# Attention norm in a two-layer hybrid backbone: root on a quarter of the columns, then through DRAM to all partitions

### What does this kernel compute?

```python
def diff_attention(q1, q2, k1, k2, v, lam):
    scale = ATTN_QK_DIM ** -0.5
    s1 = jnp.einsum('bhqd,bhkd->bhqk', q1, k1, ...) * scale
    s2 = jnp.einsum('bhqd,bhkd->bhqk', q2, k2, ...) * scale
    p = jax.nn.softmax(s1, axis=-1) - lam * jax.nn.softmax(s2, axis=-1)
    return jnp.einsum('bhqk,bhkv->bhqv', p.astype(v.dtype), v)

def rms_norm(x, g):
    y = x * lax.rsqrt(jnp.mean(x * x, axis=-1, keepdims=True) + EPS)
    return y * g

# in each of two layers: 2048 latent tokens and 256 context tokens, 4 heads,
# q and k of width 64, v of width 128
o_lat = blocked_diff_attention(rope(q1l), rope(q2l), k1_all, k2_all, v_all, lam)
o = rms_norm(o_attn, subln_g) * (1.0 - lam_init)   # over the 128 columns of a head
# then Fourier mixing and a convolution of 31 taps over other columns of the projection,
# one output projection, and a SwiGLU feed-forward part
```

### What was edited?

The sum is made for 128 tokens in each of four groups of 32 partitions, in four matmuls over a quarter of the columns, where one matmul put all 512 on every partition. Ln and Exp so run over 128 columns. SyncE then writes one partition of each group to DRAM and reads all 512 values back to every partition, and the last product waits for that. The four places, in steps after TAKE, go from 11, 15, 17, 19 to 9, 12, 14, 21.

```diff
-SCALE_AT, NORM_AT, ROOT_AT, LAST_AT = 11, 15, 17, 19
+SCALE_AT, NORM_AT, ROOT_AT, LAST_AT = 9, 12, 14, 21
...
+    rs_d = nc.dram_tensor("rs", [2, 4, 128], F32).ap()
...
-    lnb = AV(TA + 12288, (512,), F32)
+    lnb = AV(TA + 12288, (128,), F32)
+    rsq = [AV(TA + 12800 + i * 512, (128,), F32) for i in range(2)]
...  # NORM, TensorE
-                e.matmul(u.ap, lhsT=ones_bf, rhs=sqb[n_tile(l, tn) % 2], start=True, stop=True).then_inc(u.filled, 1)
+                for g in range(4):
+                    ins = e.matmul(u.ap[32 * g:32 * g + 32, 0:128], lhsT=ones_bf[:, 0:32], rhs=sqb[n_tile(l, tn) % 2][:, 128 * g:128 * g + 128], start=True, stop=True, tile_position=(0, 32 * g))
+                ins.then_inc(u.filled, 1)
...  # ROOT, ScalarE
-                    e.activation(out=lnb, in_=u.ap, func=AF.Ln, scale=1.0 / 128, bias=epsT[:, 0:1]).then_inc(u.emptied, 1)
+                    e.activation(out=lnb, in_=u.ap[:, 0:128], func=AF.Ln, scale=1.0 / 128, bias=epsT[:, 0:1]).then_inc(u.emptied, 1)
                     w.wait_ge(u.emptied, u.after)
-                    if n_t:
-                        w.wait_ge(d_att.sem, d_att.after(n_t - 1))
-                    e.activation(out=rsb.rearrange("p a b -> p (a b)"), in_=lnb, func=AF.Exp, scale=-0.5).then_inc(*a_rs.one())
+                    if n_t >= 2:
+                        w.wait_ge(st_rs.sem, st_rs.after(n_t - 2))
+                    e.activation(out=rsq[n_t % 2], in_=lnb, func=AF.Exp, scale=-0.5).then_inc(*a_rs.one())
...  # LAST, VectorE
-                    w.wait_ge(a_rs.sem, a_rs.after(n_t))
+                    w.wait_ge(ld_rs.sem, ld_rs.after(n_t))
...  # SyncE, in the order of the same list
+                if what == "ROOT":
+                    n_t = n_tile(l, arg)
+                    w.wait_ge(a_rs.sem, a_rs.after(n_t))
+                    if n_t >= 2:
+                        w.wait_ge(ld_rs.sem, ld_rs.after(n_t - 2))
+                    e.dma_start(out=rs_d[n_t % 2], in_=rsq[n_t % 2][0:128:32, :]).then_inc(*st_rs.one())
+                    w.wait_ge(st_rs.sem, st_rs.after(n_t))
+                    if n_t:
+                        w.wait_ge(d_att.sem, d_att.after(n_t - 1))
+                    e.dma_start(out=rsb.rearrange("p a b -> p (a b)"), in_=rs_d[n_t % 2].rearrange("g q -> (g q)").partition_broadcast(128)).then_inc(*ld_rs.one())
```

More of the change, by code:

```diff
@@ L404, in build_program @@
     a_lam, a_silu_c, a_square, a_shift = signal("a_lam"), signal("a_silu_c"), signal("a_square"), signal("a_shift")
+    st_rs, ld_rs = signal("st_rs", 16), signal("ld_rs", 16)
     a_rs, a_convsq, a_convsil, a_convrs = signal("a_rs"), signal("a_convsq"), signal("a_convsil"), signal("a_convrs")
```

### What does the profiler show before the change?

One profiled execution on the slowest core, in us unless ns is written; L12 is line 12 of the kernel. 1 busy time (PEld: TensorE's weight loads), 2 busy tenths in 40 slices (PEclk: granted clock), 3 DMA queues, 4 the chain that ended last, 5 costly groups with the idle time before them and its releaser, 6 DMA issues.

```text
span 2601.6 us, 38872 instructions; the slowest of 8 cores (2576.3 to 2601.6 us)
## 1 busy us (share of the span) xinstructions
PE 2218.8 (85%) x14180; PEld 957.7 (37%) x14180; DVE 1301.3 (50%) x1767; ACT 1090.0 (42%) x1356; POOL 159.9 (6%) x175
## 2 busy tenths in 40 slices
PE   1888689898667999999993889999977789999995
PEld 1334223232423455455441334222224334444441
DVE  1443478787334344344452444877852434444446
ACT  2353578787344211111113445999963421111113
POOL 2221100000000000000002121000000000000000
PEclk9999799999788999999997999999987899999997
DMA  9400665451252320330129102000112331133103
GB/s 172 102 36 14 106 95 100 76 91 47 64 113 81 49 35 15 49 49 1 25 98 188 65 31 34 34 26 26 34 72 57 121 49 27 23 49 49 25 1 129
DMA packets 98969, 160.01 MB, mean 62 GB/s; under 512 B 4312, under 2 KB 74464, under 8 KB 96352
## 3 DMA queue, kind: packets, MB, share of 16 engines
q0 software_dynamic: 77456, 73.93, 19.9%
q1 hardware_dynamic: 21328, 83.59, 9.5%
HBM read 213.47 MB, written 17.97 MB: 89 GB/s over the span
## 4 chain that ended last, share of the span: by engine, by line
PE 74%; ACT 8%; DMA 6%; DVE 5%; issue 5%; POOL 1%; ACTq 0%; DVEq 0%; SPq 0%; POOLq 0%
PE ps L827 24%; PE ps L843 12%; PE ps L620 9%; PE ps L606 5%; PE ps L805 4%; PE ps L559 4%; DMA arena<-w_ada 3%; PE ps L634 2%; PE ps L588 2%; ACT arena L875 2%; PE ps L571 2%; PE ps L519 2%; DMA arena<-rcp 2%; ACT arena L966 2%; DMA rcp<-arena 1%
## 5 line engine op out<-in xcount | busy, mean ns | idle before, releaser
L827 PE MATMUL ps<-arena 128*128 128x512 bf16 (+1 forms) x3168 | 659.6, 369 | 3.2 <-ACT arena L1081 3.2
L966 ACT ACTIVATE arena<-ps 128x1024 bf16<-128x1024 f32 x580 | 561.4, 1023 | 95.2 <-PE ps L606 93.0
L1081 ACT ACTIVATE arena<-ps 128x512 f32<-128x512 f32 (+1 forms) x198 | 113.2, 573 | 818.7 <-PE ps L827 818.7
L827 PEld LDWEIGHTS ps<-arena 128*128 128x128 bf16 x3168 | 311.2, 98 | 343.7 <-issue 10.6
L1335 DVE TENSOR_TENSOR arena<-ps,arena 128x512 bf16<-128x512 f32 (+1 forms) x198 | 130.7, 661 | 495.2 <-PE ps L827 488.9
L620 PE MATMUL ps<-arena 128*128 128x512 bf16 x1160 | 349.8, 388 | 7.4 <-DVE arena L1243 6.9
L843 PE MATMUL ps<-arena 128*128 128x512 bf16 (+1 forms) x1584 | 339.3, 369 | 12.1 <-DVE arena L1346 10.8
L1346 DVE SCALAR_TENSOR_TENSOR arena<-ps,s_modT,arena 128x512 f32<-128x512 f32 (+1 forms) x432 | 302.8, 719 | 43.9 <-PE ps L843 15.5
L1237 DVE SCALAR_TENSOR_TENSOR arena<-arena,s_vT 128x1024 f32<-128x1024 bf16 (+1 forms) x300 | 317.3, 1117 | 0.2 <-issue 0.2
L606 PE MATMUL ps<-arena 64*128 64x256 bf16 x2320 | 229.7, 277 | 37.2 <-ACT arena L966 34.0
L843 PEld LDWEIGHTS ps<-arena 128*128 128x128 bf16 x1584 | 152.9, 98 | 189.3 <-issue 28.9
(11 more groups left out here) (109 smaller groups left out, 1587.6 us busy)
## 6 DMA issues: line engine op xcount, KB each, us to landing
arena<-w_ffn POOLq DMA_DIRECT2D x30, 1024.0 KB, 18.4
arena<-w_ada POOLq DMA_DIRECT2D x24, 1024.0 KB, 9.8
arena<-rcp SPq DMA_DIRECT2D x34, 512.0 KB, 3.9
arena<-xT SPq DMA_DIRECT2D x8, 2048.0 KB, 9.2
arena<-xs SPq DMA_DIRECT2D x8, 2048.0 KB, 8.0
arena<-w_in POOLq DMA_DIRECT2D x18, 512.0 KB, 48.6
arena<-dft SPq DMA_DIRECT2D x10, 871.2 KB, 11.2
xs<-arena SPq DMA_DIRECT2D x4, 2048.0 KB, 6.9
```

What stands on the lines that cost most here:

```text
L827: ins = e.matmul(u.ap[:, 0:W], lhsT=wb[:, k, jj * 128:(jj + 1) * 128], rhs=h2T[:, k, t0:t0 + W], start=(k == 0), stop=(k == KD - 1))
L966: e.activation(out=Ebufs[n_s % NE], in_=ps.pair(u.bank), func=AF.Exp, scale=0.125).then_inc(u.emptied, 1)
L1081: e.activation(out=sgs[n_u % 2][:, 0:W], in_=u.ap[:, 0:W], func=AF.Silu).then_inc(u.emptied, 1)
```

### What were the times without the change?

| what | value |
|---|---|
| time, median of 3 runs | 2603.67 us (2603.22 to 2609.4) |
| profiled execution, its own time | 2603.14 us |
| its span (slowest core) | 2601.6 us |
| busy in the span | TensorE 85%, VectorE 50%, ScalarE 42% |
| attention, layer 1, 1750 to 1900 us | TensorE 139.19, ScalarE 140.10, VectorE 115.78 us of 150 |

### What happened to the run time?

The edit cost 1.7% of the run time.

The kernel became slower: ratio 1.0173 to the kernel before, 95% interval 1.0099 to 1.0246. Its undisturbed executions took 2643.08 and 2657.70 us; the latter is the profiled one, with a span of 2656.1 us on core 4.

A forecast was written before the change was run, and what follows sets the result against it. TensorE was taken to set the pace in layer 1's attention, with VectorE nearly full in layer 0's. Ends 17 plus layer 0's 4 minus layer 1's 13 gave 8 us, with transfer waits 10: 2614 us, range 2596 to 2630.

The forecast's parts named there:

- The direction: Whole kernel: slower by 10 us at 2614 us; chance of slower 0.56, within 0.3% 0.30, faster by over 0.3% 0.14.
- Layer 0: Attention of layer 0, context tile included: loss of 3 to 5 us from scaling at 9 and the earlier sum.
- Layer 1: Attention of layer 1: gain of 0.8 us a tile, 13 us over 16 tiles; the shorter Ln and Exp give 0.6.
- The ends: After each attention's last tile: root's DRAM trip unhidden, 6.5 us a layer, 4 us more in layer 0, sum 17 us.
- The rival forecast: Both attentions gain 0.8 us a tile, ends half hidden: 2592 us; chance of faster by over 0.3% 0.14.

### Why was the prediction right about the direction and wrong about the size?

**The main cause of the measured outcome.** The change has two parts: the quarter root with its trip through DRAM, and new places in the order for scaling, sum, root and last product. The places cost the time, above all the sum's, 12 steps after a tile's end instead of 15. TensorE works its list in order and came to the sum before VectorE had written the squares and emptied the shared PSUM bank, both of which stand behind a scaling that waits for the reciprocals from DRAM. The kernel before with nothing but the places changed ran 1.9% slower (ratio 1.019, interval 1.017 to 1.021), and the changed kernel with the old places took 2606 to 2616 us instead of 2643 to 2658. In the attention of layer 0 the places cost 36.0 us (417.9 against 381.9). With the scaling freed from the wait for the reciprocals (the division left out) 30.4 us of it went away, at the same places.

**The direction.** I forecast 2614 us, 10 us slower, with a range to 2630; it became 2643 to 2658 (ratio 1.0173, interval 1.0099 to 1.0246). The sign was right and the size far too small.

**Layer 0, where the step failed.** I said that layer 0 loses 3 to 5 us, since the scaling puts one more tap of the convolution behind VectorE's wait for the reciprocals, and the sum comes to TensorE three steps earlier and waits for the squares. It lost 37.7 us. The mechanism was named, the term was mis-sized about ninefold. What was missing:

- The wait hits TensorE, whose scores ScalarE needs, and not once but in most tiles: 12 of the 16 sums inside the attention of layer 0 waited on core 4. Before these sums TensorE stood idle 47.0 us, and 5.2 us in the kernel before; ScalarE's waits for scores rose from 76.1 to 129.4 us.
- The sum shares a PSUM bank with the matmuls of the modulation, which come in pairs, a product and then a turned copy of it. In every other tile the sum moved from behind such a pair to between its two matmuls, in the others it follows the pair more closely. It so waits for VectorE to empty the bank as well, and VectorE does that behind a scaling that waits for reciprocals: one sum waited 8.84 us with its squares already done. Of the 47.0 us some 17 passed after the squares, and some 11.5 us of such waits remained on that core when the scaling no longer waited.
- The stops lower TensorE's clock. After one stop of 5.56 us its granted clock was 0.58 on average over the next 11.7 us, in which it was busy for 11.1; four score matmuls took 0.61 us there and 0.39 elsewhere. Over the stage on that core the clock fell from 0.93 to 0.87. Against the same kernel with the old places, TensorE's busy time in this stage rose from 322.9 to 335.9 us for the same matmuls, its idle time from 59.2 to 83.3 (medians of 8 cores): by my estimate about a third of the 36.0 us is the lower clock, the rest standing still. The Trainium skill, "TensorE: Matmul & The Clock Gate", Part 1, says that the clock has two levels, 1.2 and 2.4 GHz, and drops after idling; the trace agrees, with a mean of 0.58 close to the lower level.
- The scaling's own place, two steps earlier, was worth about 10 us in layer 0 (392.2 us with it, 381.9 without), which I had not priced apart.

**Layer 1, where a gain was forecast.** I took 13 us of gain for 16 tiles, 0.6 us a tile for the shorter root and 0.2 for the earlier place and the cheaper sum. The first part was right: Ln and Exp went from 0.68 and 0.63 us to 0.36 and 0.31, and with the old places the layer took 306.8 us instead of 316.3, which is 9.5 us or 0.59 a tile. The second part had the wrong sign. The early sum waits here too, up to 1.83 us in a tile on core 4, and the new places gave back 8.0 us (314.8 against 306.8), so that only 1.5 us were left.

**The ends.** I put 6.5 us on each layer for the root's trip, with nothing to hide it, and 4 us more in layer 0: 17 us. From the last tile's end to the first Fourier matmul it was 8.7 and 4.0 us, 12.7 in all. (By my own terms, a trip of 7.6 us less 0.7 is 6.9, not 6.5.) The mechanism held; the last product waited 8.46 us for its transfer in layer 1 and VectorE's convolution work began behind it.

**The rival forecast** was 2592 us, if layer 0 gained as layer 1 does with sums never late and half of the ends is hidden. Its terms, 0.8 us in 18 and in 16 tiles against 8.5 us at the ends, give about 2585 us. Even with the old places, where hardly a sum is late, layer 0 took 381.9 us against 380.2 and gained nothing from the shorter root.

### What carries over to other kernels?

When a step is moved ahead in an in-order stream, compare the time at which that engine will reach it with the time at which its input arrives, tile by tile, and follow the input back to its slowest part: here a DRAM trip set it, and moving the consumers earlier only turned slack into stops of TensorE. Look as well at who else uses the same PSUM bank between the old place and the new one, and at what stands before its emptying in the other engine's order. A change of place and a change of form are best timed apart: the quarter root was worth 9.5 us in the attention of layer 1 and cost 11.0 us at the two ends, and the places that came with it cost 36.0 us in layer 0 and 8.0 in layer 1.

### What was not expected of the hardware?

- A stop of TensorE costs more than its length: after 5.56 us of idling the granted clock was 0.58 on average over the next 11.7 us of nearly full activity. That tile took 29.8 us at a clock of 0.77, and the next one, with nearly the same work and no such stop, 19.9 us at 1.00. Of the 9.9 us between them 6.3 are idle time of TensorE and 3.6 longer busy time (changed kernel, core 4, layer 0):

```profile
461.40:481.30 19.90, 19.25 (x226) 6.60 (x222) 17.63 (x29) 17.82 (x21) 0.87 (x1) 1.00 0.47 91
431.60:461.40 29.80, 22.82 (x216) 7.20 (x216) 17.88 (x24) 18.06 (x21) 0.94 (x2) 0.77 0.61 98
```

- Halving the size did not shorten the round trip through DRAM. At the end of layer 1 (core 4) the load of the root was issued 1.7 us after its store of 2 KB, and the product that reads the 256 KB began 5.1 us later (1986.81 - 1981.71), beside loads for the Fourier part. For the reciprocals, 4 KB out and 512 KB back, it was 1.7 and 4.4 us (1975.40 - 1970.96). These are the issues on SyncE's queue, reciprocals first:

```profile
1969.25 0.51 SPq L1492 DMA_DIRECT2D rcp<-arena  x1
1970.96 0.32 SPq L1496 DMA_DIRECT2D arena<-rcp  x1
...
1980.02 0.50 SPq L1502 DMA_DIRECT2D rs<-arena  x1
1981.71 0.32 SPq L1506 DMA_DIRECT2D arena<-rs  x1
```

The Trainium skill, "DMA: Bandwidth & Descriptors", "Anatomy of one DMA", gives a fixed cost of about 2.0 us for a DMA on GpSimd's path whatever its size; the 1.7 us between store and load on SyncE's path are of that order.
